# Expert blocks of a decoder step: gate and up in one PSUM bank, first combination moved ahead of the third quarter

**Profile.** How to read it: one execution, slowest core, us unless ns; L and a number is a source line. 1 busy time by engine, 2 the same in 40 slices (tenths; PEclk the granted TensorE clock), 3 DMA queues, 4 the chain that set the end, 5 groups by cost and what they waited for, 6 DMA issues and landing times.

```text
span 1514.3 us, 40901 instructions
## 1 busy us (share of the span) xinstructions
PE 1303.1 (86%) x16325; PEld 723.1 (48%) x16326; DVE 668.8 (44%) x1470; ACT 218.4 (14%) x495; POOL 197.2 (13%) x255
## 2 busy tenths in 40 slices
PE   5988989999999899979996997696669877879795
PEld 3446656466766445435453543353325434435352
DVE  2444557446554444525443452343314524225255
ACT  2135532312102200000000000000000000000002
POOL 2021410000202021111211111111112111110201
PEclk8999989999998799989998998798869989889897
DMA  9775992940493698799999999999999978996962
GB/s 335 257 233 182 372 401 77 386 160 1 125 374 129 277 404 374 314 430 427 428 429 429 423 422 425 425 404 427 428 418 405 419 324 370 412 429 265 428 283 119
DMA packets 66532, 506.24 MB, mean 334 GB/s; under 512 B 6640, under 2 KB 6760, under 8 KB 39636
## 3 DMA queue, kind: packets, MB, share of 16 engines
q1 hardware_dynamic: 58900, 482.30, 78.1%
q0 software_dynamic: 7584, 23.33, 4.7%
HBM read 500.48 MB, written 5.11 MB: 334 GB/s over the span
## 4 chain that ended last, share of the span: by engine, by line
PE 64%; DMA 14%; issue 7%; DVE 6%; SPq 2%; POOL 2%; ACT 2%; POOLq 1%; ACTq 0%; DVEq 0%
PE psum L580 60%; DMA ring<-in_w_gu 13%; POOL ring L2553 2%; PE psum L817 2%; ACT region L2098 1%; DMA ring<-in_w_in 1%; DVE region L2016 1%; SPq L2613 1%; DVE rstd L1732 1%; DVE region L1337 1%; DVE small L1522 0%; PE psum L849 0%; DVE region L1994 0%; SPq L2646 0%; SPq L2645 0%
## 5 line engine op out<-in xcount | busy, mean ns | idle before, releaser
L580 PE MATMUL psum<-ring,region 128*32 128x256 f32 (+3 forms) x11392 | 733.1, 392 | 136.8 <-DMA ring<-in_w_gu 129.8
L580 PEld LDWEIGHTS psum<-ring,region 128*32 128x32 f32 (+2 forms) x11392 | 390.9, 115 | 449.3 <-DMA ring<-in_w_gu 148.6
L580 PE MATMUL psum<-region 32*128 32x320 f32 (+11 forms) x2722 | 245.3, 422 | 9.7 <-DVE region L1844 2.5
L2553 POOL COPY ring<-region 128x1024 f32<-128x1024 f32 x124 | 123.7, 1041 | 864.6 <-PE psum L580 864.6
L1994 DVE TENSOR_TENSOR region<-region,psum 128x1280 f32<-128x1280 f32 x110 | 161.4, 1467 | 119.3 <-PE psum L580 119.3
L2098 ACT ACTIVATE region<-psum 128x512 f32<-128x512 f32 (+10 forms) x173 | 77.8, 455 | 742.5 <-PE psum L580 650.0
L1874 DVE TENSOR_SCALAR region<-psum,region 128x320 f32<-128x320 f32 x55 | 30.3, 551 | 342.8 <-PE psum L580 342.8
L580 PEld LDWEIGHTS psum<-region 128*32 128x32 f32 (+6 forms) x2722 | 98.4, 137 | 132.1 <-issue 87.3
L580 PE MATMUL psum<-region,ring 128*128 128x320 f32 x576 | 161.2, 436 | 0.1
L580 PEld LDWEIGHTS psum<-region,ring 128*128 128x128 f32 x576 | 108.0, 190 | 46.8 <-issue 4.3
L2408 ACT ACTIVATE region<-region 128x256 f32<-128x256 f32 x54 | 22.5, 417 | 321.5 <-DVE region L2016 321.5
(11 more groups left out here) (354 smaller groups left out, 765.1 us busy)
## 6 DMA issues: line engine op xcount, KB each, us to landing
ring<-in_w_gu SPq DMA_DIRECT2D x128, 2048.0 KB, 11.7
ring<-in_w_down SPq DMA_DIRECT2D x33, 2048.0 KB, 10.1
region<-in_w_down SPq DMA_DIRECT2D x31, 2048.0 KB, 9.4
ring<-in_w_in SPq DMA_DIRECT2D x11, 2048.0 KB, 19.4
ring<-in_cache_k SPq DMA_DIRECT2D x64, 256.0 KB, 4.3
ring<-in_cache_v POOLq DMA_DIRECT2D x64, 256.0 KB, 5.8
ring<-in_w_ada SPq DMA_DIRECT2D x8, 2048.0 KB, 13.3
ring<-in_w_ada SPq DMA_DIRECT2D x8, 1024.0 KB, 14.4
```

The costliest lines, as they stand in the source:

```text
L580: return pe.matmul(out, lhsT, rhs, start=start, stop=stop, skip_group_check=True)
L2553: pool.tensor_copy(ring[:, moe_slot[n], part], landing[i][:, part])\
```

**Old kernel.**

| | before |
|---|---|
| median of 3 runs | 1521.2 us (1515.08 to 1524.36) |
| profiled execution: own time | 1515.99 us |
| profiled execution: span | 1514.3 us |
| PE busy | 1303.1 us (86%) |
| DVE busy | 668.8 us (44%) |
| ACT busy | 218.4 us (14%) |
| mean HBM rate over the span | 334 GB/s |
| chain that ended last, by engine | PE 64%, DMA 14%, issue 7%, DVE 6% |

**Reference program.**

```python
gu = xb @ p['w_gu'][e] + p['b_gu'][e]              # xb: the expert's tokens, 1024 wide; gu: 2048 wide
gate = jnp.minimum(gu[:, :D_FF], SWIGLU_LIMIT)     # 7.0
up = jnp.clip(gu[:, D_FF:], -SWIGLU_LIMIT, SWIGLU_LIMIT)
act = (up + 1.0) * gate * jax.nn.sigmoid(SWIGLU_ALPHA * gate)
return (act @ p['w_down'][e] + p['b_down'][e]).astype(F32) * w[:, None]
```

**Modification.** Gate and up share one PSUM bank of 512 columns: the lane of a group holds its 256 gate columns and its 256 up columns, and one product writes both. The bias rows are written the same way and ahead of the wait for the gathered tokens. The first combination goes ahead of the third quarter instead of behind it. VectorE takes the minimum of both halves in one operation, after the whole last quarter, and then the maximum of the up half alone. ScalarE copies the gathered tokens of the next block ahead of the sigmoid instead of behind it.

```diff
-        act_g = E.take(WIDE)
+        act_gu = E.take(2 * WIDE)
+        act_g, act_u = act_gu[:, 0:WIDE], act_gu[:, WIDE:2 * WIDE]
         act_s = E.take(WIDE)
-        act_u = E.take(WIDE)
...
-        B_GATE, B_UP, B_Y, B_HG, B_SUM = 0, 1, 2, 3, 4
+        B_GATE_UP, B_Y, B_HG, B_SUM = 0, 2, 3, 4
...
+            def spread_pair(lhsT, rhs_at, start, stop):
+                pair = psum[:, B_GATE_UP, :].rearrange("s (q f) -> s q f", q=2)
+                for c in range(GROUPS):
+                    last = mm(pair[LANES[c]], lhsT, rhs_at(slice(WIDE * c, WIDE * c + WIDE)), start, stop)
+                return last
...
             def bias_rows():
-                for q, out_bank in ((0, B_GATE), (1, B_UP)):
-                    spread(out_bank, bias_hot[0:3 * NE, :],
-                           lambda cols: gu_bias[:, FF * q + cols.start:FF * q + cols.stop], True, False)
+                both = gu_bias.rearrange("p (q f) -> p q f", q=2)
+                spread_pair(bias_hot[0:3 * NE, :], lambda cols: both[:, :, cols], True, False)
...
-                u = ring[:, moe_slot[c], :].rearrange("p (j f) -> p j f", j=2)
-                steps = [(j, q) for j in range(2) for q in range(2)] if c < 3 else [(0, 0), (1, 0), (0, 1), (1, 1)]
-                for j, q in steps:
-                    last = spread((B_GATE, B_UP)[q], hgT[:, 2 * c + j, :],
-                                  lambda cols: u[:, j, FF * q + cols.start:FF * q + cols.stop],
-                                  False, c == 3 and j == 1)
-                    if c == 3 and (j, q) == (1, 0):
-                        last.then_inc(gate_full, 1)
+                u = ring[:, moe_slot[c], :].rearrange("p (j q f) -> p j q f", j=2, q=2)
+                for j in range(2):
+                    last = spread_pair(hgT[:, 2 * c + j, :], lambda cols: u[:, j, :, cols], False,
+                                       c == 3 and j == 1)
                 last.then_inc(unit_read[c], 1)
...
             def expert_block(b, expert, before_expert, load_next):
 
+                pe.wait_ge(bias_hot_ready, b + 1)
+                pe.wait_ge(gate_up_clamped, b)
+                bias_rows()
                 pe.wait_ge(hgT_copied, b + 1)
-                pe.wait_ge(bias_hot_ready, b + 1)
-                pe.wait_ge(gate_clamped, b)
-                pe.wait_ge(up_clamped, b)
-                bias_rows()
                 gate_up_quarter(0, expert)
                 gate_up_quarter(1, expert)
...
                 gather(b + 1)
-                gate_up_quarter(2, expert)
-                next_expert = load_next()
                 pe.wait_ge(y_copied, b)
                 pe.wait_ge(selw_ready, b)
                 combine(0)
+                gate_up_quarter(2, expert)
+                next_expert = load_next()
                 gate_up_quarter(3, expert)
                 pe.wait_ge(added, 2 * b - 1)
                 combine(1)
...
-                dve.wait_ge(gate_full, b + 1)
+                dve.wait_ge(unit_read[3], b + 1)
                 if not first:
                     dve.wait_ge(act_ready, b)
                     dve.wait_ge(act_turned, b)
-                dve.tensor_scalar(act_g, psum[:, B_GATE, 0:WIDE], LIMIT, None, ALU.min).then_inc(gate_clamped, 1)
-                dve.wait_ge(unit_read[3], b + 1)
-                dve.tensor_scalar(act_u, psum[:, B_UP, 0:WIDE], LIMIT, -LIMIT, ALU.min, ALU.max)\
-                    .then_inc(up_clamped, 1)
+                dve.tensor_scalar(act_gu, psum[:, B_GATE_UP, 0:2 * WIDE], LIMIT, None, ALU.min)\
+                    .then_inc(gate_up_clamped, 1)
+                dve.wait_ge(gate_up_clamped, b + 1)
+                dve.tensor_scalar(act_u, act_u, -LIMIT, None, ALU.max).then_inc(up_clamped, 1)
                 hot(next_expert)
...
             def expert_block(b, first):
-                act.wait_ge(gate_clamped, b + 1)
+                copy_turned_gathered(b + 1, False)
+                act.wait_ge(gate_up_clamped, b + 1)
                 if not first:
                     act.wait_ge(gs_ready, b)
                 act.activation(act_s, act_g, ACT.Sigmoid, scale=ALPHA).then_inc(gate_sig, 1)
-                copy_turned_gathered(b + 1, False)
```

More of the change, by code:

```diff
@@ L430, in build @@
         unit_read = [sem(f"unit_read{i}") for i in range(RING)]
-        gate_clamped = sem("gate_clamped")
+        gate_up_clamped = sem("gate_up_clamped")
         gate_sig = sem("gate_sig")
@@ L436, in build @@
         act_turned = sem("act_turned")
-        gate_full = sem("gate_full")
         bias_hot_ready = sem("bias_hot_ready")
@@ L1218, in _ @@
                     pe.wait_ge(*drained("h2", j, half))
-            for b in (B_GATE, B_UP, B_HG):
+            for b in (B_GATE_UP, B_HG):
                 pe.wait_ge(bank_free[b], used[b])
@@ L2015, in expert_block @@
                     dve.wait_ge(act_turned, b)
-                dve.tensor_scalar(act_g, psum[:, B_GATE, 0:WIDE], LIMIT, None, ALU.min).then_inc(gate_clamped, 1)
-                dve.wait_ge(unit_read[3], b + 1)
-                dve.tensor_scalar(act_u, psum[:, B_UP, 0:WIDE], LIMIT, -LIMIT, ALU.min, ALU.max)\
-                    .then_inc(up_clamped, 1)
+                dve.tensor_scalar(act_gu, psum[:, B_GATE_UP, 0:2 * WIDE], LIMIT, None, ALU.min)\
+                    .then_inc(gate_up_clamped, 1)
+                dve.wait_ge(gate_up_clamped, b + 1)
+                dve.tensor_scalar(act_u, act_u, -LIMIT, None, ALU.max).then_inc(up_clamped, 1)
                 hot(next_expert)
                 dve.wait_ge(gate_sig, b + 1)
-                dve.wait_ge(gate_clamped, b + 1)
                 dve.tensor_tensor(act_g, act_g, act_s, ALU.mult).then_inc(gs_ready, 1)
@@ L2423, in _ @@
             bias_down(range(5, KT))
-            act.wait_ge(gate_clamped, 1)
+            act.wait_ge(gate_up_clamped, 1)
             act.activation(act_s, act_g, ACT.Sigmoid, scale=ALPHA).then_inc(gate_sig, 1)
```

**Estimate beforehand.** The expert stage was taken as mostly bound by the stream of weights, with TensorE setting the pace in some 20 of 55 blocks. 0.25 us more a block, times 20, or 5 us at most, gave 1523 us, between 1511 and 1532 us.

**Effect.** Change in run time: +0.82%.

The changed kernel took 1533.5 us (median of 5 runs, 1519.45 to 1538.47) against 1521.2 us: ratio 1.0082, 95% interval 1.0041 to 1.0122. It is slower by about 1%.

What follows compares the result with a forecast made beforehand.

Steps and rivals of the forecast that it cites:

- there, time saved or lost in a block only moves a wait for weights: Expert stage, where DMA runs full at 428 GB/s (700 to 850 us): a block's length was claimed not to change the time.
- 20 blocks bound by TensorE: Expert stage: some 20 of the 55 blocks, in short runs sharing an expert, estimated from the trace's windows.
- The sum: Expert stage: 0.25 us more a block, times 20, or 5 us at most, part vanishing where the stream recovers.
- The price of a block: Blocks bound by TensorE: bias rows 0.4 us later, 0.15 us allowed for an operand change saved; net 0.25 us more.
- Two quarters side by side: Third and fourth quarter of a block: one change of operand falls away, allowed 0.15 us a block.
- 512-column products stream no faster than 256-column ones: Gate and up products: wide ones halve the instructions, not the columns, so a quarter's 1.93 us stays.
- The strongest way to a loss: Block ends: later bias rows cost 0.45 us in all 55 blocks, giving 1546 us; slower by over 1% had chance 0.06.

Runs made afterwards that it cites:

- both repairs: Changed kernel with the third quarter directly behind the down product and the one-hot column ahead of the joint clamp: 1509.82 us, ratio 0.9973.

**Why the prediction was wrong.**

It forecast 1523 us and no change that matters, with 1532 us as the upper bound. The kernel came out at 1533.5 us, 0.4 to 1.2% slower than before.

**The main cause of the loss**, as far as the runs separate it, is that each block became longer where I had thought a block's length free. The next block's bias rows now wait for the joint minimum, the maximum and the one-hot column, and start 0.29 us later behind the second combination than before. Two runs split the change. With the first combination alone put back behind the third quarter, and the rest as changed, the kernel still took 1531.07 us against 1516.42 us before (ratio 1.0081, interval 1.0049 to 1.0113). Its blocks lasted 15.00 us instead of 14.75 us, and in its profile the 42 intervals from block to block without a long wait for weights summed to 630.4 us instead of 620.8 us, 9.6 of the 14.0 us that its expert stage grew by. With the first combination alone moved, and the rest as before, the time was 1520.24 us, not resolved from before (1.0017, 0.9987 to 1.0047). So most of the loss is in the rest of the change. The whole change has a block of 14.86 us, since the moved combination takes 0.14 us back, but the time doesn't fall with it. And with the one-hot column made ahead of the joint minimum in the changed kernel, the block fell to 14.37 us and the time from 1533.8 to 1519.6 us; the 42 intervals gave 13 of these 14 us.

Two more things take part. One is the refill of the ring of weight units. With the combination ahead of the third quarter, the third unit of an expert is ordered 9.70 us after the first instead of 8.99 us, and the two units queued ahead of it take 9.80 us to transfer. With the combination alone moved, blocks were 0.23 us shorter and the time didn't fall. With the third quarter moved to a place right behind the down product, the unit was ordered 6.88 us after the first, and the changed kernel took 1518.8 us instead of 1533.8 us; but that is earlier than before the change, so it shows what an early refill is worth and not what the delay cost. With this and the early one-hot column together it was 1509.8 us. The other is TensorE's clock, which fell to 1.2 GHz in each long wait for weights. The mean granted clock was 0.931 before and 0.925 in the changed kernel. From the scatter of the runs within each kernel (about 12 us for 0.01) I estimate that some 7 of the 17 us go with it. Whether the clock costs this by itself or only follows from later weights no run tests. So how the loss divides among block length, refill and clock stays open, and so does why either repair alone brings nearly all of it back; that the transfers then bind at their own pace is argued, not shown.

**The step that failed first** was "there, time saved or lost in a block only moves a wait for weights". I took a DMA share of 1.0 in the window from 700 to 850 us as proof that transfers set the pace and TensorE had slack. But TensorE's idle 14.2 us in that window were 11.7 us of waits for the weights of one expert and 2.4 us of nine short waits for ScalarE's copy between blocks (waits view of the window, the kernel before):

```profile
PE psum L580 <- DMA ring<-in_w_gu: 11.7, 2, 10.5
PE psum L580 <- ACT region L2098: 2.4, 9, 0.3
```

For the rest it ran 14.75 us blocks back to back. Over the whole stage 42 of the 54 intervals had no long wait, where I had counted 20 blocks bound by TensorE. Both were at their limit, within 1% of each other: 29.5 us for the two blocks that many experts have, 29.4 us for the six units of an expert (six times 2.097 MB at 428 GB/s). There a change that lengthens a block is paid in nearly every block: 42 intervals longer by 9.6 us for 0.25 us a block, as told above. The Trainium skill ("Perfetto Trace Analysis", Roofline) puts the bound of a single core at its 16 DMA engines, about 435 GB/s in all; the 428 GB/s seen here agree. A stream at that bound can't catch up.

**The step that was missing** was the refill. I asked what the moved combination does for TensorE and not what it does to the unit that the third quarter reads. The order of the products inside a block is also the order in which buffers come free. The sum put the long intervals at nothing; in two profiles of the changed kernel they grew by 6.8 and 10.7 us.

**The price of a block** was right in its parts and too high in sum. The joint minimum was put at 0.69 us (a line through its two rows gives 0.68) and took 0.69 us; the maximum at 0.3 to 0.42 us, and took 0.29 us. The bias rows came 0.29 us later relative to the second combination, not 0.4 us. Two quarters side by side saved 0.16 us, where 0.15 us was allowed. The net is 0.11 us a block, not 0.25 us. Twenty blocks at 0.25 us made 5 us, and the 42 intervals without a long wait did grow by 5.0 us. That is luck: a price over twice too high met a count half the true one. The rest of the loss lies in the long intervals and the last block.

**What held:** that 512-column products stream no faster than 256-column ones. TensorE's products fell from 16325 to 12585, a mean product on the ring of weights rose from 394 ns (256 columns) to 632 ns (512 columns), and the stretch from bias rows to weight spreading, with two quarters and a down product in it, is 7.22 us for 7.25 us. The Trainium skill ("Perfetto Trace Analysis", Matmuls) says that larger matmuls are more efficient than smaller ones where they are possible; in this trace the difference is 0.03 us.

The strongest way to a loss was named as later bias rows that cost their 0.45 us in all 55 blocks, at 1546 us. Its direction and mechanism were right, and its count nearer the truth than the 20 of the forecast; its price was four times too high.

**What to carry to other kernels.**

When work is moved ahead of a product that empties a streamed buffer, write down when each buffer is handed back before and after, and set the gap beside the time of the transfers that are still queued. A window in which DMA is full and the compute engine is also busy without waits has two bounds, not one: compare the time of one round on each (here 29.5 and 29.4 us) before calling either slack. When a compute engine waits long for transfers, look at its clock in the same rows before putting the whole interval down to the wait. And make early what needs nothing of the step before it: the one-hot column, moved ahead of an operation that it does not need, shortened each block by 0.49 us.

**What the runs showed of the hardware that was not expected.**

The transfers' own pace was not constant. A 16 KB packet of the weights normally took 611 ns. By the packets' records from 535 us of the span on, 866 of some 23,000 took over 640 ns in the kernel before and 1222 in the kernel after, 862 and 880 ns on average; per engine the excess over 611 ns came to 16.0 and 22.5 us. With the third quarter moved earlier it was 12.3 us, with both repairs 12.8 us. I had taken the slow packets for a sequel of the moments in which fewer than 12 of the 16 DMA engines had work, some 10 us after each long idle gap; but with the combination put back, where those moments are gone, there were 1219 slow ones as well. On the whole the profiled executions that took longer had more of them, from 587 in one of 1511 us to 1540 in one of 1542 us. Whether they are a cause or only a sign of something else stays open.

The clock after a long wait was not constant either. In the kernel before, five of the 11 intervals with a long wait had a granted clock of 0.72 to 0.73 and took 30.4 to 31.4 us; the other six had 0.76 to 0.83 and took 27.1 to 29.4 us. In the changed kernel the same two groups stood six to five in one profile and eight to three in another. What decides between the two, no run shows.
